# The last 128 gate columns of a hybrid encoder layer: plain fp32 products in place of three rounded passes

### What is the reference?

```python
        h = layer_norm(ALPHA * h + conv_ffn(h, w_up[i], conv_w[i], conv_b[i], w_down[i]),
                       ln2_g[i], ln2_b[i])
        gate = jax.nn.sigmoid(h @ w_ple_gate[i])
        h = h + gate * (p[i] @ w_ple_proj[i])
```

### Which lines change?

The last 128 columns of the gate weights are no longer split: every second task takes 384 columns in place of 512, so these columns stay in the slot as loaded. ScalarE copies the four turned banks once more, in full fp32, into `h2T` (over a buffer that is free by then), each pair of banks once VectorE has made its low parts. The third piece becomes eight plain fp32 products of `h2T` and the loaded weights, behind a wait for these four copies; the second piece's loop is written out.

```diff
+        h2T = over("h2T", res_sq, [NK, P])
...
         def gate_part(q):
 
-            return q // GATE_PARTS, slice(q % GATE_PARTS * (UNIT // GATE_PARTS),
-                                          (q % GATE_PARTS + 1) * (UNIT // GATE_PARTS))
+            first = q % GATE_PARTS * (UNIT // GATE_PARTS)
+            return q // GATE_PARTS, slice(first, first + (PIECES[0], PIECES[1])[q % 2].stop - q % 2 * W)
...
-            for n in range(1, len(PIECES)):
-                for k in range(NK):
-                    gate_high_rows(n, k)
-                for k in range(NK):
-                    last = gate_low_rows(n, k)
-                last.then_inc(gt_done, 1)
+            for k in range(NK):
+                gate_high_rows(1, k)
+            for k in range(NK):
+                last = gate_low_rows(1, k)
+            last.then_inc(gt_done, 1)
+            pe.wait_ge(n_raw, 4)
+            for k in range(NK):
+                last = mm(bank(GATE_BANK[2])[:, 0:P], h2T[:, k, :],
+                          slots[SLOT[f"gate{k // 2}"]][:, gate_columns(k, PIECES[2])], start=k == 0, stop=k == NK - 1)
+            last.then_inc(gt_done, 1)
...
+            for q in range(4):
+                act.wait_ge(n_lo, q // 2 + 1)
+                copy(h2T[:, 2 * q:2 * q + 2, :].rearrange("p k t -> p (k t)"), bank(T_BANK[q])[:, 0:QUARTER])\
+                    .then_inc(n_raw, 1)
```

More of the change, by code:

```diff
@@ L273, in build @@
         ple_done, centred_d, centred_a = sem("ple_done"), sem("centred_d"), sem("centred_a")
-        n_var, n_rstd, n_cg, n_h, n_T, n_hi, n_lo = (
-            sem("n_" + n) for n in ("var", "rstd", "cg", "h", "T", "hi", "lo"))
+        n_var, n_rstd, n_cg, n_h, n_T, n_hi, n_lo, n_raw = (
+            sem("n_" + n) for n in ("var", "rstd", "cg", "h", "T", "hi", "lo", "raw"))
         gate_hi_s, gate_lo_s = sem("gate_hi"), sem("gate_lo")
```

### Where does the old version spend its time?

One profiled execution on the slowest core, in us unless ns is written; L12 is line 12 of the kernel. 1 busy time (PEld: TensorE's weight loads), 2 busy tenths in 40 slices (PEclk: granted clock), 3 DMA queues, 4 the chain that ended last, 5 costly groups with the idle time before them and its releaser, 6 DMA issues.

```text
span 252.6 us, 5383 instructions; the slowest of 8 cores (250.5 to 252.6 us)
## 1 busy us (share of the span) xinstructions
PE 245.2 (97%) x1844; PEld 230.8 (91%) x1844; DVE 175.1 (69%) x372; ACT 108.8 (43%) x218; POOL 3.7 (1%) x15
## 2 busy tenths in 40 slices
PE   7789999999999999999999999999999999999994
PEld 7579999789999999999999999999999999998794
DVE  0089885688859977076788568877887787787722
ACT  0223320598712117812754464455446455641221
POOL 2000010000000000000000000000000000000000
PEclk9999999999999999999999999999999999999999
DMA  4899999992045999997278799999999998900002
GB/s 130 278 348 335 341 361 334 337 330 74 0 170 180 326 311 354 333 353 278 82 287 276 230 329 291 340 329 346 340 353 332 355 327 306 344 6 0 4 0 83
DMA packets 12074, 63.99 MB, mean 253 GB/s; under 512 B 1680, under 2 KB 3344, under 8 KB 4880
## 3 DMA queue, kind: packets, MB, share of 16 engines
q1 hardware_dynamic: 10512, 61.56, 71.5%
q10 hardware_dynamic: 1536, 2.10, 2.6%
HBM read 62.73 MB, written 0.52 MB: 250 GB/s over the span
## 4 chain that ended last, share of the span: by engine, by line
PE 91%; DMA 4%; SPq 2%; DVE 1%; issue 1%; ACT 0%; DVEq 0%; ACTq 0%
PE bank L672 31%; PE bank L378 7%; PE bank L606 6%; PE bank L384 6%; PE bank L371 5%; PE bank L373 5%; PE bank L372 5%; DMA slot<-lead 4%; PE bank L690 4%; PE bank L681 4%; PE bank L683 4%; PE bank L759 2%; PE bank L753 2%; PE bank L752 2%; PE bank L593 1%; SPq L333 1%
## 5 line engine op out<-in xcount | busy, mean ns | idle before, releaser
L672 PEld LDWEIGHTS bank<-hT,slot 128*128 128x128 f32 x672 | 78.4, 190 | 1.8
L672 PE MATMUL bank<-hT,slot 128*128 128x130 f32 x672 | 78.8, 275 | 0.0
L1330 DVE SCALAR_TENSOR_TENSOR conv_ab<-bank,conv,conv_ab 128x128 f32<-128x128 f32 x84 | 29.4, 349 | 16.2 <-ACT conv_ab L951 11.4
L994 DVE TENSOR_TENSOR down_lo<-slot,down_hi 128x1024 fp32r<-128x1024 f32 x22 | 26.8, 1216 | 0.1
L951 ACT ACTIVATE conv_ab<-bank,conv 128x128 f32<-128x128 f32 x42 | 19.1, 455 | 14.8 <-PE bank L672 14.7
L790 ACT ACTIVATE down_hi<-slot 128x1024 fp32r<-128x1024 f32 x22 | 23.0, 1046 | 1.2 <-DMA slot<-w_units 1.2
L790 ACT ACTIVATE part<-slot 128x512 fp32r<-128x512 f32 (+1 forms) x20 | 17.5, 877 | 9.9 <-DMA slot<-lead 9.1
L963 ACT ACTIVATE conv_ab<-conv_ab 128x128 f32<-128x128 f32 x22 | 6.8, 310 | 33.4 <-DVE conv_ab L1330 33.4
L994 DVE TENSOR_TENSOR part<-slot,part 128x512 fp32r<-128x512 f32 (+1 forms) x20 | 20.1, 1005 | 0.0
L681 PE MATMUL bank<-down_hi,g_hi 128*128 128x512 f32 x44 | 19.2, 436 | 0.0
L378 PE MATMUL bank<-slot,slot 128*128 128x130 f32 x160 | 18.0, 275 | 0.0
(11 more groups left out here) (223 smaller groups left out, 401.0 us busy)
## 6 DMA issues: line engine op xcount, KB each, us to landing
slot<-w_units SPq DMA_DIRECT2D x48, 1024.0 KB, 9.9
slot<-x_units SPq DMA_DIRECT2D x6, 1024.0 KB, 31.2
slot<-lead SPq DMA_DIRECT2D x4, 256.0 KB, 10.5
gains<-ln SPq DMA_DIRECT2D x1, 1024.0 KB, 10.5
ple_w<-w_units SPq DMA_DIRECT2D x1, 1024.0 KB, 12.7
slot<-xw ACTq DMA_DIRECT2D x3, 256.0 KB, 9.5
slot<-lead ACTq DMA_DIRECT2D x2, 256.0 KB, 10.2
slot<-lead SPq DMA_DIRECT2D x3, 128.0 KB, 3.9
```

The lines of the kernel that those rows point to most:

```text
L672: last = mm(dst, w[:, part, k, :], x[:, k, :], start=k == 0, stop=k == NK - 1)
L994: return V.tensor_tensor(dst, src, hi.bitcast(fp32), ALU.subtract)
L1330: last = V.scalar_tensor_tensor(out=c, in0=u, scalar=par[:, 2 - back:3 - back], in1=c, op0=ALU.mult, op1=ALU.add)
```

### How fast was the old version?

| what | before |
|---|---|
| time, median of 3 | 255.69 us (255.52 to 277.71) |
| the profiled execution's own time | 254.16 us |
| its span, slowest core (all cores) | 252.6 us (250.5 to 252.6) |
| TensorE matmul busy | 245.2 us, 97% |
| VectorE busy | 175.1 us, 69% |
| ScalarE busy | 108.8 us, 43% |
| chain that ended last, TensorE's share | 91% |
| third gate piece: sigmoid; product; sum; store to landing | 0.28; 0.29; 0.29; 1.6 us |

### Did it help?

The edit saved 0.57% of the run time.

| what | before | after |
|---|---|---|
| time, median of 22 executions each | 256.4 us | 254.66 us |
| ratio, 95% interval | | 0.9943 [0.9923, 0.9962] |
| the profiled execution's own time | 254.16 us | 254.49 us |
| its span, slowest core (all cores) | 252.6 us (250.5 to 252.6) | 252.9 us (249.7 to 252.9) |
| TensorE matmul busy | 245.2 us, 97% | 244.5 us, 97% |

A forecast was written before the change was run, and what follows sets the result against it. TensorE was taken to bound the last ten microseconds: replacing 2.64 us of rounded products with 1.85 us of plain ones saves about 0.79 us, so 255.69 - 0.79 = 254.90 us. Range: 254.2 to 255.7 us.

The forecast's parts named there:

- The price of a plain product: Gate product's last 128 columns: 16 records at 0.117 us, scaled to 128 columns, take 1.85 us.
- The feared other end: Gate product's last piece: weight loads don't hide, 16 records cost 0.19 us each, 3.04 us; time 256.1 us; no separate chance.
- The copies: Four new ScalarE copies, 4 x 0.38 us, fit idle time 239.38 to 242.66 us, ending some 5 us before the third piece.
- What stands behind the third piece: End of the kernel: sigmoid, two VectorE operations and store stay as they are after TensorE ends about 0.79 us earlier.
- The narrower weight splits: FFN: save about 0.16 us in each of eight tasks on ScalarE and VectorE, worth nothing to the time.
- The sum: Whole kernel: 255.69 - 0.79 = 254.90 us, a gain of 0.3%.

### Why the kernel got faster, and where the prediction was short

**The main cause is the shorter third piece of the gate product.** TensorE takes 1.80 us for 16 records of plain fp32 where it took 2.64 us for 24 rounded products of 128 columns, a saving of 0.84 us at the very end of the chain, where only a sigmoid, two VectorE operations and a store follow. With this piece alone changed, and the weight splits at their old width (the plain products then read the weights' low parts, which leaves out most of that piece's sum but none of its instructions), the kernel took 253.33 us against 254.37 us before, a ratio of 0.9965 [0.9948, 0.9982], and the mean span over all cores fell by 0.90 us, with a standard error of 0.07 us; the whole change, beside the same executions, lowered that span by 0.94 us.

**The price of a plain product held.** The prediction took 0.117 us a record from other plain products of the kernel, two records for each product, scaled it to 128 columns, and summed 1.85 us for sixteen. The trace has 1.80 us, 0.1125 us a record. The feared other end, that each record would cost its weight load's 0.19 us and the piece 3.04 us, did not come: the 16 weight loads do last 0.19 us each, but they overlap and take 1.92 us together.

Counting passes would have forecast the wrong way. The Trainium skill, page "FP8 and Floating Point Precision", section "TensorE Precision Notes", says that a true fp32 product takes four passes through the array; four in place of three, at the 0.110 us that each rounded pass took here, would make the piece, as an estimate, 32 x 0.110 = 3.5 us, longer than the 2.64 us before. The trace doesn't bear out that way of costing: it has two records for a plain product, and at 128 columns each takes about as long as one rounded pass, 0.1125 against 0.110 us. How many passes lie within a record isn't shown by any run here.

**The copies cost nothing.** It was predicted that the four new ScalarE copies fit into idle time and end some 5 us before they are needed. They took 1.45 us in all and ended 5.7 us before the first weight load that reads them.

**What stands behind the third piece kept its length.** Sigmoid, product and sum take 0.29, 0.30 and 0.29 us in the chain, before and after. So the stretch from the last FFN product's start to the end, 20.5 to 20.6 us before and 19.6 to 19.8 us after, became shorter by some 0.8 us on every core, which is what the third piece saved.

**The narrower weight splits were taken to be worth nothing; they are worth some 0.2 us or less.** They take 1.1 us of work off VectorE and 0.9 us off ScalarE during the FFN, in eight tasks of 0.14 and 0.11 us each, where 0.16 us was forecast. Alone, with the third piece still three rounded passes (reading other weights), they gave a ratio of 0.9985 [0.9969, 1.0002], and a mean span 0.19 us shorter, 2.4 times its standard error; added to the shorter third piece, they gave 0.04 us, half of its standard error. With the remaining splits left out as well, 9.9 us on VectorE and 9.0 us on ScalarE, the mean span was only 0.18 us below that of the changed kernel, 1.9 times its standard error. The shortest FFN of any core is 111.7 to 111.9 us in every one of these traces, and the up-projection's matmuls show no idle time before them.

**The sum missed the size of the whole, and its near hit on the time is in part luck.** The forecast gain was 0.79 us. In the first comparison, 22 executions of each kernel, it was 1.5 us (1.0 to 2.0); in the second, 12 executions beside those of the kernel before on one chip, it was 1.07 us, with a ratio of 0.9958 [0.9942, 0.9974]. The saving of 0.84 us lies within the second interval and just outside the first. The forecast time of 254.9 us is near the first comparison's 254.66 us because the forecast started from 255.69 us, where the kernel before took 256.4 us: that miss of 0.7 us cancels the one in the gain. In the second comparison the kernel before took 254.37 us and the changed kernel 253.17 us, below the forecast's 254.2 to 255.7 us. What the working supports is a difference, and not a time.

The third piece explains 0.84 us, the splits 0.2 us or less. What is left of the first comparison is not explained by a run. The time is that of the slowest of eight cores, and what makes a core the slowest differs from execution to execution. In the trace after, a weight transfer of 13.85 us held TensorE of the slowest core for 1.7 us; in the trace before, the slowest core had lost up to 2 us against the others ahead of the FFN; and the two profiled spans (252.6 us before, 252.9 us after) show no gain at all. Between the two comparisons the same two kernels' times differ by 2.0 and 1.5 us. Scatter of this kind can account for the rest, but that it does is argued, not shown.

### What carries over to other kernels?

Price a product by the records of its own width, not by its number of passes: three rounded passes of 128 columns took 0.33 us, one plain fp32 product of 128 columns 0.225 us, so the last and narrowest piece of a split product is the place to ask whether splitting still pays. For wider pieces the order turns: in an earlier part of this kernel rounded passes of 256 columns start 0.12 us apart, 0.36 us for three, while its plain products of 256 columns took 14.3 / 64 = 0.223 us a record, 0.45 us a product.

Where the time is the slowest of eight cores, compare the changed stretch core by core, and the mean span, before a difference of the slowest spans is explained.

### What did the hardware show that was not expected?

A rounded pass of 128 columns isn't cheaper in step with its columns. In the chain of waits of the kernel before, these are the low-part products of the first piece's second half (four of 512 columns) and of the second piece (eight of 384); eight of 128 columns in the third piece took 0.91 us:

```profile
241.64 0.93 PE bank L759 x4
...
245.40 1.41 PE bank L759 x8
```

That is 0.93 / 4 = 0.233 us, 1.41 / 8 = 0.176 us and 0.91 / 8 = 0.114 us for one, or 0.45, 0.46 and 0.89 ns a column: at 128 columns each column costs twice as much, and a plain record of the same width (0.1125 us) costs no more. The granted clock was 1.00, the 2.4 GHz level, in all three. The rounded passes of 256 columns in an earlier part of the kernel before, at the same clock, start 0.12 us apart (L373, L371 and L372, at 90.07, 90.19 and 90.31 us), 0.47 ns a column: down to 256 columns the time falls with the width, and from there to 128 columns hardly any more. Whether it is the weight load or the narrow operand that sets this floor was not tried. One group of the same kernel points to the load: plain products with 64 stationary columns in place of 128, and the same 128 moving columns, took 3.7 / 64 = 0.058 us a record (L593, weight loads of 0.137 us in place of 0.19 us). But they write two halves of the partitions in turn and might overlap for that reason, so this doesn't show it. The Trainium skill, page "TensorE: Matmul & The Clock Gate", section "Back-to-back issue gap", says that the spacing in a stream of weight loads and matmuls is set by both together, with 81 ns at 128 columns and 131 ns at 512. These rows agree that narrow products cost more a column; but their times, 0.114 us at 128 columns and 0.233 us at 512, are longer than the section's figures for these widths, and the measured times are the ones to price with here.
